# Eight of the 31 taps of a depthwise convolution summed on POOL instead of VectorE

**Profiler page.** How to read it: one execution, slowest core, us unless ns; L and a number is a source line. 1 busy time by engine, 2 the same in 40 slices (tenths; PEclk the granted TensorE clock), 3 DMA queues, 4 the chain that set the end, 5 groups by cost and what they waited for, 6 DMA issues and landing times.

```text
span 1550.7 us, 14655 instructions
## 1 busy us (share of the span) xinstructions
PE 1327.5 (86%) x4896; PEld 711.4 (46%) x4896; DVE 795.5 (51%) x2237; ACT 288.1 (19%) x826; POOL 174.7 (11%) x228
## 2 busy tenths in 40 slices
PE   4988689999999767779999999987799999999980
PEld 2434445554555333444555555554345444444440
DVE  0205789998999981313443434444242254443535
ACT  0112224432442321211111111010000100111010
POOL 0100100000000001000000000000100231332305
PEclk9998799999999978899999999988799999999995
DMA  8684000300000213351114110022198999999936
GB/s 303 232 282 151 1 21 1 136 28 28 1 28 14 111 38 130 139 226 28 41 39 165 41 42 14 14 95 92 41 317 274 356 367 348 335 366 341 352 136 211
DMA packets 131077, 228.12 MB, mean 147 GB/s; under 512 B 17097, under 2 KB 95863, under 8 KB 130980
## 3 DMA queue, kind: packets, MB, share of 16 engines
q1 hardware_dynamic: 115819, 207.24, 38.2%
q0 software_dynamic: 14608, 17.87, 3.5%
q10 hardware_dynamic: 576, 2.10, 0.3%
HBM read 218.36 MB, written 45.25 MB: 170 GB/s over the span
## 4 chain that ended last, share of the span: by engine, by line
PE 82%; DVE 7%; issue 5%; DMA 3%; ACT 2%; POOL 1%; SPq 1%; POOLq 0%; ACTq 0%; DVEq 0%
PE bank L704 26%; PE bank L1093 15%; PE bank L1072 9%; PE bank L890 8%; PE bank L1099 8%; PE bank L1035 2%; PE bank L989 2%; PE bank L1088 2%; DVE W L1492 2%; PE bank L1059 1%; DMA W<-in_cache_mem_k 1%; PE bank L803 1%; DMA W<-in_w_mk 1%; ACT W L1390 1%; DVE G L1438 1%
## 5 line engine op out<-in xcount | busy, mean ns | idle before, releaser
L704 PE MATMUL bank<-W,G 128*128 128x512 f32 (+3 forms) x992 | 409.8, 571 | 9.8 <-DMA W<-in_w_mk 6.6
L704 PEld LDWEIGHTS bank<-W,G 128*128 128x128 f32 (+1 forms) x992 | 184.2, 188 | 215.0 <-issue 207.4
L1492 DVE SCALAR_TENSOR_TENSOR W<-W,dwT 128x128 f32<-128x128 f32 (+1 forms) x1080 | 280.2, 335 | 0.0
L1093 PE MATMUL bank<-W 128*128 128x512 f32 x528 | 234.4, 597 | 1.7 <-DVE W L1913 1.7
L1093 PEld LDWEIGHTS bank<-W 128*128 128x128 f32 x528 | 101.0, 192 | 129.0 <-issue 126.7
L890 PE MATMUL bank<-W 128*128 128x512 f32 (+1 forms) x288 | 130.3, 612 | 11.9 <-DVE W L1598 8.0
L1099 PE MATMUL bank<-W 128*128 128x512 f32 x264 | 124.0, 613 | 15.2 <-ACT W L1390 15.2
L1072 PE MATMUL bank<-W 128*128 128x512 f32 (+1 forms) x288 | 133.4, 624 | 0.6 <-DVE W L1758 0.6
L583 POOL TENSOR_SCALAR st<-st 128x1 f32<-128x1 f32 (+5 forms) x58 | 13.2, 228 | 988.8 <-DVE st L1800 297.5
L1913 DVE TENSOR_TENSOR W<-bank,cvec 128x512 f32<-128x512 f32 x66 | 42.6, 685 | 122.6 <-PE bank L1088 122.5
L1927 DVE SCALAR_TENSOR_TENSOR G<-W,dwT,G 128x1024 f32<-128x1024 f32 (+1 forms) x72 | 92.2, 1281 | 15.8 <-issue 8.3
(11 more groups left out here) (264 smaller groups left out, 1287.7 us busy)
## 6 DMA issues: line engine op xcount, KB each, us to landing
W<-in_w_exp_gate SPq DMA_DIRECT2D x33, 1024.0 KB, 7.8
W<-in_w_exp_up SPq DMA_DIRECT2D x33, 1024.0 KB, 10.3
W<-in_w_exp_down SPq DMA_DIRECT2D x33, 1024.0 KB, 12.2
y_scratch<-W SPq DMA_DIRECT2D x33, 512.0 KB, 4.6
y_scratch<-LG SPq DMA_DIRECT2D x1, 8192.0 KB
W<-in_cache_mem_k SPq DMA_DIRECT2D x8, 1024.0 KB, 5.4
W<-in_cache_mem_v SPq DMA_DIRECT2D x8, 1024.0 KB, 7.8
W<-in_w_in SPq DMA_DIRECT2D x4, 1792.0 KB, 23.6
```

Source lines behind the costliest of these rows:

```text
L704: mm = pe.matmul(bank[0:rows, at:at + hi - lo], HT[:, c, 0:rows], w[:, c, lo:hi], start=(c == 0), stop=(c == DC - 1))
L1093: mm = pe.matmul(B[2 + par][:, :], HG[par][:, c, :], WGU[u][:, c, :], start=(c == 0), stop=(c == DC - 1))
L1492: dve.scalar_tensor_tensor(y, src, w, y, ALU.mult, ALU.add).then_inc(M["conv_tap"], 1)
```

**Starting point.**

| what | before |
|---|---|
| median of 3 runs | 1550.33 us (1545.64 to 1557.37) |
| the profiled execution's own time | 1552.51 us |
| its span | 1550.7 us |
| PE (matmuls), busy share of the span | 1327.5 us, 86% |
| DVE (VectorE) | 795.5 us, 51% |
| ACT (ScalarE) | 288.1 us, 19% |
| POOL (GpSimd) | 174.7 us, 11% |
| VectorE's taps, all (L1492) | 1080 instructions, 280.2 us busy |
| mixer, 350 to 400 us: PE / DVE / POOL busy | 46.72 / 45.99 / 3.78 of 50 us |
| granted TensorE clock there | 1.00 |
| first taps of one tile and of the next | 389.59 us and 440.84 us |
| PE L699 after an idle stretch in the mixer | 19.4 us in 7 stretches |

**Computes.**

```python
def conv_module(u, past, dw_w, dw_b, ln_g, ln_b):
    full = jnp.concatenate([past, u], axis=1)          # 30 rows of past, then the tile
    y = lax.conv_general_dilated(full, dw_w[:, None, :], window_strides=(1,), padding='VALID',
                                 dimension_numbers=('NWC', 'WIO', 'NWC'), feature_group_count=D_CONV)
    y = jax.nn.silu(layernorm(y + dw_b, ln_g, ln_b))   # 31 taps, 512 channels
    return y, full[:, -(CONV_WIDTH - 1):]
...
  h = RMSNorm(x); [q|k|v|glu_a|glu_b] = h @ w_in
  attn = sliding-window attention of q, k, v;  conv = conv_module(glu_a * sigmoid(glu_b))
  x += concat(attn, conv) @ w_out
  x += cross attention to a memory of 256 rows
  x += mixture of experts (32 experts in 4 groups, two chosen for each token)
```

**Modification.**

`POOL_TAPS = 8`. For prompt tiles 1 to 8 POOL multiplies the source at taps 23 to 30 by their weights, all four channel groups in one instruction of 128 x 512 elements, and adds the products up in `PSUM_T` (in SBUF, despite its name): 8 multiplications and 7 additions, each waiting for the one before. VectorE does 92 taps of such a tile, and one addition of `PSUM_T`, 128 x 512. The sum stands in POOL's program at the head of the turn, before the reciprocal square root of the layer norm. Tile 0 keeps its 124 taps. The cuts between the pieces of taps are drawn anew. `PSUM_T` and `PPROD` lie where the last quarter of `w_mq` goes, so that quarter is loaded after the last tile's taps.

```diff
+POOL_TAPS = 8
...
+        PSUM_T = view(W, RMQ + 7168, CC, 128)
+        PPROD = view(W, RMQ + 7680, CC, 128)
+
+        def last_tap(s):
+
+            return CC * TAPS if s == 0 else CC * (TAPS - POOL_TAPS) + 1
+
+        def taps_to(s):
+
+            return sum(last_tap(r) for r in range(s + 1))
...
-                    load_rows(sp, w_mq, i["w_mq"][0], M["wmq_in"])
+                    load_rows(sp, w_mq[:, 0:6, :], i["w_mq"][0, 0:768], M["wmq_in"])
+                if s1 == NT:
+                    sp.wait_ge(M["conv_tap"], taps_to(NT - 1))
+                    load_rows(sp, w_mq[:, 6:8, :], i["w_mq"][0, 768:1024], M["wmq_in"])
...
+            def past_taps(s):
+
+                pool.wait_ge(M["uT_ready"], s + 1)
+                pool.wait_ge(M["halo"], s)
+                pool.wait_ge(M["conv_tap"], taps_to(s - 1))
+                w = view(dwT, 0, CC, TAPS)
+                for tap in range(TAPS - POOL_TAPS, TAPS):
+                    first, last = tap == TAPS - POOL_TAPS, tap == TAPS - 1
+                    prod = PSUM_T if first else PPROD
+                    pool.tensor_tensor(prod, UT[s % 2][:, :, tap:tap + 128], bc(w[:, :, tap], 128, 2), ALU.mult).then_inc(M["mean_eps"], 1)
+                    means[0] += 1
+                    pool.wait_ge(M["mean_eps"], means[0])
+                    if not first:
+                        a = pool.tensor_tensor(PSUM_T, PSUM_T, PPROD, ALU.add)
+                        if last:
+                            a.then_inc(M["past_sum"], 1)
+                        else:
+                            a.then_inc(M["mean_eps"], 1)
+                            means[0] += 1
+                            pool.wait_ge(M["mean_eps"], means[0])
+
             for it in range(NT + 2):
                 s1, s2, s3 = it, it - 1, it - 2
+                if 1 <= s2 < NT:
+                    past_taps(s2)
                 if s3 >= 0:
                     n = rows_of(s3)
                     pool.wait_ge(M["lnr_ready"], s3 + 1)
...
             def conv_taps(s, k0, k1):
 
                 n = rows_of(s)
-                base = CC * TAPS * s
+                base = taps_to(s - 1) if s else 0
                 for k in range(k0, k1):
+                    if s and k == last_tap(s) - 1:
+                        dve.wait_ge(M["conv_tap"], base + k)
+                        dve.wait_ge(M["past_sum"], s)
+                        dve.tensor_tensor(Y[s], Y[s], PSUM_T, ALU.add).then_inc(M["conv_tap"], 1)
+                        continue
...
-            CUTS = [28, 40, 60, 68, 80, 116]
+            CUTS = [24, 32, 48, 56, 64, 88]
```

More of the change, by code:

```diff
@@ L264, in build @@
         M = {n: sem(n) for n in """c_in small_in wmk_in wmv_in win_in wout_in wmq_in wmo_in dist_in wr_in skv_in rconst_in
-            moved_out vec_tdone vec_ready mhalf_ready mean_eps
+            moved_out vec_tdone vec_ready mhalf_ready mean_eps past_sum
             x_sq x_rs z_ready zt_done ht_ready
@@ L377, in load_rows @@
             rows = src.rearrange("(c p) n -> p c n", p=128)
-            for c in range(0, DC, 2):
+            for c in range(0, dst.shape[1], 2):
                 eng.dma_start(dst[:, c:c + 2, :], rows[:, c:c + 2, :]).then_inc(landed, 16)
@@ L808, in _ @@
                     n3 = rows_of(s3)
-                    pe.wait_ge(M["conv_tap"], CC * TAPS * (s3 + 1))
+                    pe.wait_ge(M["conv_tap"], taps_to(s3))
                     if 0 <= s2 < NT:
@@ L1219, in _ @@
                     else:
-                        act.wait_ge(M["conv_tap"], CC * TAPS * max(s2 - 1, 1))
+                        act.wait_ge(M["conv_tap"], taps_to(max(s2 - 2, 0)))
                         act.wait_ge(M["halo"], s2)
@@ L1513, in _ @@
                 if 1 <= s3:
-                    conv_taps(s3, CUTS[5], CC * TAPS)
+                    conv_taps(s3, CUTS[5], last_tap(s3))
                 if 0 <= s2 < NT:
@@ L1626, in _ @@
                 if 0 <= s2 < NT:
-                    conv_taps(s2, CUTS[4 if s1 < NT else 3], CUTS[5] if s2 else CC * TAPS)
+                    conv_taps(s2, CUTS[4 if s1 < NT else 3], CUTS[5] if s2 else last_tap(0))
                 if 0 <= s3:
@@ L1635, in _ @@
                     if s2 + 1 < NT:
-                        dve.wait_ge(M["conv_tap"], CC * TAPS * max(s2, 1))
+                        dve.wait_ge(M["conv_tap"], taps_to(max(s2 - 1, 0)))
                         if s2 == 0:
```

**Outcome.** The kernel now needs 3.1% more time.

| | before | after |
|---|---|---|
| median, beside one another | 1552.32 us (6 runs, 1545.64 to 1563.03) | 1602.24 us (6 runs, 1589.22 to 1609.03) |
| profiled execution's own time / span | 1552.51 / 1550.7 us | 1603.46 / 1601.6 us |
| mean length of five full turns of the mixer | 51.25 us | 56.44 us |
| start of cross attention (64-row transposes) | 609.68 us | 651.98 us |
| from there to the end | 941.0 us | 949.6 us |

The change made the kernel slower: ratio 1.0307, 95% interval 1.0254 to 1.036. Of the 50.9 us between the two spans, 42.3 arise in the mixer, the only stage where arithmetic moved: 25.9 in five full turns (5.18 each), 15.0 in what follows them, 1.4 before them. A full turn is counted from one start of TensorE's row-transposes of `Z` to the next, 224.24 to 480.51 us before and 225.63 to 507.82 us after, divided by five.

What follows compares the result with a forecast made beforehand. The prediction took the mixer's 51.25 us turns, with TensorE and VectorE both over 90% busy and ending on VectorE, as the bound. About 5 us lost in each of eight turns, 41, less 8 at the end: 33 us, so 1583, range 1523 to 1622.

Steps and rivals of the forecast that it cites:

- That taps and POOL's passes take turns: In the mixer, VectorE's taps and POOL's passes, both reading two SBUF operands, were forecast to largely take turns.
- The sum's length: POOL's added work in a mixer turn: 15 chained passes over 512 elements, 1.2 us each, 18 us in all.
- How late the diagonal comes: VectorE's diagonal for TensorE in a mixer turn: near 409.5 instead of 401.60, 8 us late, about 5 a turn net.
- The gap of 2.8 us at the turn's end: TensorE's idle time before its next transposes, 2.81 us, which it could give back in each mixer turn.
- the 19.4 us in seven stretches: TensorE's idle time ahead of its next transposes in the mixer, summed over seven stretches before the change.
- the prediction's way to the other side: Mixer engines run side by side, passes under 1 us, root in time: 1525 us; faster by over 1% given 0.28.
- the size of a turn: Growth of a mixer turn: diagonal 8 us late, less the 2.8 us gap, about 5 us a turn over eight turns.
- The end of the mixer: The drained last turn of the mixer may give back most of its 7.8 us of removed VectorE work, taken as 8.
- What the prediction put down to POOL's order: The layer norm's root stands behind POOL's sum; undisturbed, the sum ends at 401, costing TensorE one or two us.

**Why the prediction was right, and which of its terms were off.**

**Main cause.** On VectorE, passes that read two tensors from SBUF, and one-operand passes from SBUF to SBUF, take turns with POOL's passes that read SBUF, and POOL loses almost nothing in it. A tap takes 0.27 us alone and about one gets through for each POOL pass of 1.05 or 1.27 us. Under POOL's sum, 15 passes for a tile, the first 24 taps of a tile took 14.6 us instead of the 6.4 they take with POOL idle. Behind them stand VectorE's copy, from which POOL makes the square root of the layer norm, and the diagonal matrix that VectorE makes of the root for TensorE. Both came late with the taps, and TensorE waited 5.08 us for the diagonal in every full turn, where it had not waited before. With POOL's sum left out (and its eight taps with it) the kernel took 1532.65 us, with the sum 1602.24; with the sum running beside a VectorE that kept all its taps, 1624.64 against 1551.14 before. With POOL writing for as long but reading nothing, 20 taps kept 5.39 us and the kernel took 1543.67 us. Whether a POOL pass that reads one tensor would hold taps as well was not tried.

**Direction and size.** A slower kernel was forecast at 0.57, 1583 us, range 1523 to 1622. It took 1602.24.

**That taps and POOL's passes take turns** was the deciding step, and it held. The Trainium skill, "SBUF — State Buffer", section "Who interferes with whom", says that a VectorE instruction with two SBUF inputs contends with a GpSimd instruction that reads SBUF, not with one that only writes. By that rule, this case agrees: six taps took 6.5 us under reading passes, 20 took 5.39 under memsets and 5.34 with POOL idle. The same section of the Trainium skill says that a VectorE instruction in a two-port performance mode contends with GpSimd too. The one-operand passes would fit that, four of which took 2.39 us under memsets, 4.49 under the sum and 1.11 alone; in which mode they ran, no row shows. The forecast left them out.

**The sum's length.** Forecast 15 passes of 1.2 us, 18 us; measured 18.48 with the waits between.

**How late the diagonal comes.** Forecast 8 us late in a turn; measured 5.8: from the turn's first transposes to TensorE's product 29.38 us (395.06 to 424.44), before 23.60 (378.00 to 401.60). The forecast let nothing through during the passes and all 32 taps after them; in fact ten of the 24 taps went through, about one for each pass.

**The gap of 2.8 us at the turn's end** came back, as forecast, but in six turns, where the forecast had it in all eight: of the 19.4 us in seven stretches that were laid to the mixer, 16.9 in six are its own, and the seventh, 2.51 us, stands ahead of cross attention and stayed. With the sum left out a turn went from 51.25 to 48.40 us, which also bears out what the prediction's way to the other side counted on: 1525 us forecast for engines side by side, 1532.65 measured without the sum.

**The clock** was not in the sum. Behind the 5.08 us wait the granted clock fell (0.73 from 425 to 434 us), and the 16 matmuls there took 8.31 to 9.71 us instead of 7.03: 1.9 us a turn on average. This and the smaller delay nearly cancelled: a turn grew by 5.18 us where 5 were forecast. That the size of a turn was met so closely is luck.

**The end of the mixer** is where the sum went wrong. The prediction gave back 8 us in the last, drained turn, as if removed taps were worth their full time there. From the last full turn's end to the start of cross attention the kernel took 144.16 us after and 129.17 before: 15 us more, where two more turns of 5 less 8 would be 2. Of these, 8.5 us lie in the last turn that projects a tile (from one start of the score matmuls to the next 56.99 us, before 48.52): its diagonal is late and its matmuls are slow as in the others, but no transposes of a new tile follow it, and there was no gap of 2.8 us to give back. The other 6.5 lie in the drained turn and what follows. There POOL's sum holds the first 24 taps just the same: TensorE waited 11.22 us for the diagonal instead of 5.04. The 16 taps fewer behind it save 4.2 us (8.48 for 32, 12.68 for 48 before), but VectorE then waits 6.17 us for the output projection, 3.32 before. Even with the sum left out, the whole stretch took 124.94 us, only 4.2 less than before. At the other end, the turn of the first prompt tile grew by 0.2 us only (62.77, before 62.55) where 5 were forecast: before, VectorE had waited 4.61 us for TensorE just behind these taps. So the mixer grew by 42.3 us, not by 33.

**What the prediction put down to POOL's order**, that the root stands behind the sum, did not bind: POOL was idle 4.26 us ahead of the root. VectorE's taps were the late ones. With memsets in place of the sum the root did come late by POOL's order, and a turn took 0.97 us longer than with no POOL work there; the prediction gave one or two us for this. Moving the sum behind the root made the kernel slower still, 1637.81 us, since all of it then fell on taps.

**The rest of the difference**, 8.6 us of the two profiles, lies behind the mixer, in work that was not changed; the forecast had nothing for it. From cross attention to the end the six profiled executions took 941.0 (before), 949.6 (changed), 935.3 (sum left out), 952.6 (POOL only writing), 935.9 (all taps on VectorE and the sum beside them) and 939.2 us (sum behind the root), with no order to them: the same 32 matmuls take 13.98 us in one tile and 15.2 to 16.9 in another. The kernel of the 935.3 us has the later load of the weight too, so that is not the cause. What decides this was not tried.

**What to carry to other kernels.**

Before elementwise work goes to POOL, look at what VectorE does in the same stretch: count its passes that read two tensors from SBUF, and charge each POOL pass that reads SBUF to VectorE nearly in full there (here 10 to 14 us lost on 15 passes, for 7.8 us of work removed). Reads from a bank and a reduction on VectorE were safe company here (the score work under the sum kept its 2.73 and 2.29 us), so the place of POOL's passes in the turn matters: the same 15 cost VectorE 10.0 us where about seven of them lay beside the score work, and 14.3 where all lay beside taps and the diagonal. Removed work is worth its time only in a turn that waits for it. A wait of five microseconds on TensorE had a second price behind it, here 1.9 us of slower matmuls on average.

**What the runs showed of the hardware.**

- The exchange is one-sided: under a chain of POOL passes VectorE got about one tap in for each pass, while POOL's passes kept 1.05 and 1.27 us, but for one addition of 1.39 in each sum.
- It does not go by tile: an addition of 8 columns of `st` took 1.18 us instead of 0.17 while POOL worked on `W`.
- A long POOL pass need not hold taps: in the kernel before, a power over ten columns (1.96 us), which reads little, lay under twelve taps that took 3.23 us, as twelve taps without it do (3.23 at 396.23 us).
- POOL's memsets hold VectorE's one-operand passes between two SBUF tiles (2.39 us for four instead of 1.11), but not the taps (5.39 us for 20, 5.34 with POOL idle).
